# GpSimd subtracts each projection's weight tile in four instructions of a quarter of the columns

## The chip, the cores and the metric

The kernel runs on one core of one Trainium2 chip. The metric is the device time of one execution in microseconds, the median of several executions. The profile is of one execution of its own.

## The reference

Two transformer blocks on 1024 tokens of width 1024, all in float32:

```python
h = rmsnorm(x, g) * (1 + scale) + shift        # scale, shift, gate from a conditioning vector
x = x + gate1 * rmsnorm(windowed_gqa(h, w_qkv) @ w_o, g1)
x = x + gate2 * rmsnorm(swiglu(modulated(x), ffn_w_in, ffn_w_out), g2)
...
proj = h @ w_in                                # second block: mLSTM branch and latent attention branch
merged = g_m * (y_m @ w_branch_m) + g_a * (y_a @ w_branch_a)
x = x + gate1 * (merged @ w_out)
x = x + gate2 * moe(modulated(x))              # 32 experts, top 2
```

The change bears on the plain products among these: `@ w_o`, `@ ffn_w_out`, the latent part of `h @ w_in`, the gates and the two branch products, and `@ w_out`.

## The kernel before, in words

Activations lie transposed, with the 1024 tokens in the free dimension. A float32 product is made of three products of rounded operands: a tensor is split into `hi`, its value rounded to the type that TensorE takes in one pass, and `lo`, what the rounding left. TensorE adds `w_hi*hi`, `w_hi*lo` and `w_lo*hi` in PSUM.

**gemm (line 407)** makes such a product over a list of weight tiles. A tile has 128 partitions and 1024 columns (eight blocks of 128 rows of the weight), and 1408 columns in `ffo` (the FFN's output product, two tiles of half the rows for each 128 outputs). Each engine runs its own program, and they meet at semaphores:

- SyncE (line 463 and 464) loads raw tile s into one of two buffers, after `hi_made` and `lo_made` have both counted tile s-2, whose raw values lay there.
- ScalarE (line 505, `split`) waits for the load and for the product of tile s-2, and rounds the raw tile to `w_hi`.
- GpSimd (lines 550 to 557) waits for `w_hi` and writes `w_lo = raw - w_hi`, then counts `lo_made` up by one, on its last instruction for the tile.
- TensorE (line 604) waits once a tile for `lo_made`, then runs the tile's matmuls of 512 columns (line 612): 48 for a tile of 1024 columns, six for each block of 128 rows.

The first tile of a product is made elsewhere: by VectorE (line 576), by `FirstWeights` (lines 107, 111 and 115), or by `NextProduct` at the end of the product before (lines 135 and 140). GpSimd's instructions at line 555 are those of the other tiles. Which products there are, by their names in the profile, in order of time: `wo` (8 tiles), `ffo` twice (16 tiles each), `lat` (7 tiles), `ga` (16 tiles), `gm` (16 tiles), `go` (8 tiles). `ga` and `gm` alternate a tile that meets `h` and a tile that meets the branch's output.

Beside these, the activations are split as well. ScalarE rounds them (line 2117 or 2152) and VectorE subtracts (line 2122 and, in `ffo`, line 2191): `branch_s_lo = branch - branch_s_hi`, both inputs in SBUF. In `gm` the class LateHalves has VectorE finish the mLSTM branch first (line 2828) and then subtract eight tiles of 1024 columns in a row, while TensorE works on the first weight tile. In `wo` and `ffo` VectorE also runs chains of multiply-adds for the modulation (line 199), both inputs in SBUF.

`lat` opens with the class LastNorm, which writes the order out by hand. TensorE's queue (first_pair, lines 1469 to 1499) is: the sum of squares of y (line 1489); the products of two early blocks of h with weight tiles 0 and 1, each after `w_lo_made` of its tile (line 1477); the eight sums of squares of the new x (line 1493), as ScalarE delivers them (line 1518) from VectorE's updates (lines 1553 and 1555); the products of the six other early blocks; and then those of the second half of h, which need the norm (ScalarE 1521, VectorE's reciprocal 1558, then 1567, 1527, 1530, 1570). GpSimd makes `lat_w_lo` of tile 1 in this opening.

Of the kernel before, what the change touches and what calls it, by code (L numbers as in the profile page):

```python
# [15 lines left out]
F32 = mybir.dt.float32  # L16
# [4 lines left out]
ALU = mybir.AluOpType  # L21
# [96 lines left out]
class NextProduct:  # L118
# [18 lines left out]

    def on_pool(self, pool):
        pool.wait_ge(self.hi_made, 1)
        self.nc.gpsimd.tensor_tensor(self.lo, self.raw, self.hi.bitcast(F32), ALU.subtract).then_inc(self.lo_made, 1)  # L140

    def on_dve(self, dve):
        self.halves.subtract(dve, range(0, self.early))
# [263 lines left out]
def gemm(chip, name, w_dram, n_m, n_k, hi, lo, n, banks_read, on_act=None, on_dve=None, on_pool=None,  # L407
# [23 lines left out]
    def sums(u):  # L431
        return chip.psum[:, 2 * u:2 * u + nh, :].rearrange("p h t -> p (h t)")
# [18 lines left out]
    with nc.Block() as block:  # L451
        @block.sync
        def _(sp):
            sp.sem_inc(hi_made, 2 + ready)
            sp.sem_inc(lo_made, 2 + ready)
            if ready:
                sp.sem_inc(w_in[0], 16)
            if "sp" in start:
                start["sp"](sp)

            def load(s, slot):
                sp.wait_ge(hi_made, s + 1)
                sp.wait_ge(lo_made, s + 1)
                sp.dma_start(w_raw[:, slot, :], w_dram[ds(s), :, :].rearrange("m p n -> p (m n)")).then_inc(w_in[slot], 16)

            def body(j, is_last, steps):
                for v in range(steps):
                    load(per * j + v, v % 2)
                    if on_sp and v % chunks == chunks - 1:
                        on_sp(sp, j, v // chunks)  # L470

            def loaded_body():
                for v in range(1, per):
                    load(v, v % 2)
                    if first_sp and v == 1:
                        first_sp(sp)
                    if on_sp and v // chunks == 1 and v % chunks == 0:
                        on_sp(sp, 0, 0)
                if on_sp:
                    on_sp(sp, 0, 1)  # L480
                if second_sp:
                    second_sp(sp)

            if ready:
                loaded_body()
                with sp.Fori(1, n_pairs - 1) as j:
                    body(j, False, per)
                body(n_pairs - 1, True, tail)
            else:
                pairs(sp, body)  # L490
            if ahead:
                ahead.end_sp(sp)
            if following:
                sp.wait_ge(hi_made, per * (n_pairs - 1) + tail + 1)
                sp.wait_ge(lo_made, per * (n_pairs - 1) + tail + 1)
                following.on_sp(sp)
            if "sp" in end:
                end["sp"](sp)
# [39 lines left out]
        @block.gpsimd  # L538
        def _(pool):
            if "pool" in start:  # L540
                start["pool"](pool)

            def body(j, is_last, steps, first=False):
                for v in range(steps):
                    if first and v == 0:
                        if not ready:
                            pool.wait_ge(first_lo, 1)
                            pool.sem_inc(lo_made, 1)
                        continue
                    pool.wait_ge(hi_made, per * j + v + 3)  # L550
                    parts = 4 if chunks > 1 else 1
                    width = n_kc * P // parts
                    for part in range(parts):
                        cols = slice(part * width, (part + 1) * width)
                        last = nc.gpsimd.tensor_tensor(w_lo[:, v % 2, cols], w_raw[:, v % 2, cols], w_hi[:, v % 2, cols].bitcast(F32),  # L555
                                                       ALU.subtract)
                    last.then_inc(lo_made, 1)
                    if on_pool and v % chunks == chunks - 1:
                        u = v // chunks
                        on_pool(pool, j, u, sums(u), used, chunks * (2 * j + u + 1) + 2)  # L560

            body(0, False, per, first=True)
            with pool.Fori(1, n_pairs - 1) as j:
                body(j, False, per)
            body(n_pairs - 1, True, tail)
            if following:
                following.on_pool(pool)
            if "pool" in end:
                end["pool"](pool)
# [3004 lines left out]
def experts_programs(chip, raw, xg, h_tm_dram, sums_dram, more_rows, token_ids, slot_w, weights, in_blk, of_blk, combine):  # L3574
# [226 lines left out]
    def on_dve(dve, t_stored):  # L3801
# [57 lines left out]
        combine.on_dve(dve, psum_o)  # L3859

    return {"sp": on_sp, "pool": on_pool, "pe": on_pe, "act": on_act, "dve": on_dve}


# [372 lines left out]
```

## Time and profile before

| what | us |
|---|---|
| median of three executions | 3117.35 (3113.71 to 3119.39) |
| the profiled execution, its time | 3115.84 |
| the profiled execution, its span in the profile | 3114.1 |
| TensorE busy with matmuls | 2939.1 |
| GpSimd busy | 606.5 |

The span runs from the first to the last recorded instruction; 1.7 us of the execution's time lie around it. The profiled execution is 1.5 us under the median. TensorE's mean granted clock was 0.977 of full speed.

### The profile page before, as it was taken

What the parts mean: (1) busy time and instruction counts of PE and PEld (TensorE: products, weight loads), DVE (VectorE), ACT (ScalarE), POOL (GpSimd) and SP (SyncE); (2) the same over time, 40 slices, a digit from 0 to 9 for tenths busy, and PEclk for the clock granted to TensorE, in tenths of its full rate; (3) what the DMA queues carried; (4) which work ended last, traced back from release to release, by engine and by line L of the source; (5) the groups of instructions that cost most, each with busy time, mean ns of one, the idle gap of its engine ahead of it and who ended that gap; (6) DMA issues with size and microseconds to landing.
All of it is one profiled execution on the core that took longest, in us unless ns stands there. A gap on an engine that the chain in (4) does not pass through costs nothing. (4 is left out here: it accounts for less than half of the span.)

```text
span 3114.1 us, 39048 instructions
## 1 busy us (share of the span) xinstructions
PE 2939.1 (94%) x14127; PEld 2336.5 (75%) x14127; DVE 1843.4 (59%) x2953; ACT 1309.4 (42%) x2058; POOL 606.5 (19%) x398
## 2 busy tenths in 40 slices
PE   7999998999998979899999999999999997999999
PEld 4777775788887867677777788777868775888886
DVE  6444487778876567744444222443462325999997
ACT  4444343642223232434333312222131215999996
POOL 1111011000001545210000122112112211443443
PEclk9999999999999999999999999999999998999999
DMA  6100044564445755300000122001212224778774
GB/s 239 35 21 7 7 175 183 183 222 172 146 154 197 282 223 205 110 27 14 14 13 7 66 71 101 27 27 54 88 54 72 87 72 175 261 257 271 258 266 172
DMA packets 111130, 390.57 MB, mean 125 GB/s; under 512 B 22900, under 2 KB 29332, under 8 KB 99856
## 3 DMA queue, kind: packets, MB, share of 16 engines
q1 hardware_dynamic: 76872, 336.50, 29.7%
q10 hardware_dynamic: 16408, 35.79, 3.2%
q0 software_dynamic: 17712, 16.52, 2.4%
q8 instruction: 77, 1.26, 0.2%
q14 instruction: 61, 0.50, 0.1%
HBM read 393.66 MB, written 74.53 MB: 150 GB/s over the span
## 5 line engine op out<-in xcount | busy, mean ns | idle before, releaser
L612 PE MATMUL psum<-ff_g,ffo_w_split 128*128 128x512 f32 x1056 | 254.9, 401 | 31.4 <-POOL ffo_w_split L555 25.4
L612 PEld LDWEIGHTS psum<-ff_g,ffo_w_split 128*128 128x128 f32 x1056 | 202.2, 193 | 79.8 <-POOL ffo_w_split L555 30.6
L555 POOL TENSOR_TENSOR ffo_w_split<-ffo_w_raw,ffo_w_split 128x352 fp32r<-128x352 f32 x120 | 135.7, 1160 | 623.9 <-ACT ffo_w_split L505 623.9
L3806 DVE TENSOR_TENSOR ex_g_lo<-ex_g_raw,ex_g_hi 128x1024 fp32r<-128x1024 f32 x188 | 220.9, 1216 | 1.9 <-ACT ex_g_hi L3744 1.9
L898 PE MATMUL psum<-fi_t_sum_hi,fi_w_sum 128*128 128x512 f32 x704 | 220.2, 389 | 0.0
L3744 ACT CAST ex_g_hi<-ex_g_raw 128x1024 fp32r<-128x1024 f32 x188 | 192.0, 1054 | 2.7 <-PE psum L3688 2.7
L898 PEld LDWEIGHTS psum<-fi_t_sum_hi,fi_w_sum 128*128 128x128 f32 x704 | 132.2, 188 | 27.4
L3686 PE MATMUL psum<-ex_g_hi,ex_x_hi 128*128 128x512 f32 x376 | 151.2, 402 | 0.0
L3687 PE MATMUL psum<-ex_g_lo,ex_x_hi 128*128 128x512 f32 x376 | 147.4, 392 | 0.0
L3688 PE MATMUL psum<-ex_g_hi,ex_x_lo 128*128 128x512 f32 x376 | 147.4, 392 | 0.0
L898 PE MATMUL psum<-fi_t_sum_lo,fi_w_sum 128*128 128x512 f32 x352 | 136.9, 389 | 0.0
L1984 ACT ACTIVATE ba_probs<-ba_logits,ba_stats 128x385 f32<-128x385 f32 (+1 forms) x128 | 75.5, 590 | 140.2 <-DVE ba_stats L2024 138.6
L3646 POOL DMA_INDIRECT expert_sums<-ex_o,token_ids x46 | 86.8, 1887 | 224.7 <-DMA expert_sums<-ex_o,token_ids 175.8
L3811 DVE TENSOR_TENSOR ex_d_lo<-ex_d_raw,ex_d_hi 128x1024 fp32r<-128x1024 f32 x94 | 114.8, 1221 | 24.2 <-ACT ex_d_hi L3751 24.2
L959 ACT CAST fi_w_sum<-fi_sum 128x512 fp32r<-128x512 f32 x88 | 54.4, 622 | 173.7 <-PE psum L898 106.0
L2989 DVE SCALAR_TENSOR_TENSOR ml_wt<-psum,ml_ew 128x512 f32<-128x512 f32 (+3 forms) x48 | 26.3, 547 | 139.7 <-PE psum L3039 139.6
L3751 ACT CAST ex_d_hi<-ex_d_raw 128x1024 fp32r<-128x1024 f32 x94 | 99.0, 1053 | 3.9
L2018 DVE CUSTOM_DVE_ANT_0 ba_logits<-psum,ba_bias,ba_logits 128x384 f32<-128x384 f32 (+1 forms) x128 | 74.3, 580 | 30.6 <-issue 30.6
L2084 PE MATMUL psum<-ba_v,ba_pt 128*128 128x64 f32 x704 | 87.1, 273 | 0.3
L2421 ACT ACTIVATE la_pr<-psum,la_stats 128x128 f32<-128x128 f32 (+3 forms) x64 | 47.4, 740 | 94.0 <-DVE la_stats L2504 93.9
L2084 PEld LDWEIGHTS psum<-ba_v,ba_pt 128*128 128x128 f32 x704 | 85.0, 194 | 1.1 <-issue 1.1
L505 ACT CAST ffo_w_split<-ffo_w_raw 128x1408 fp32r<-128x1408 f32 x30 | 41.1, 1371 | 105.0 <-PE psum L612 42.8
(604 smaller groups left out, 7771.4 us busy)
## 6 DMA issues: line engine op xcount, KB each, us to landing
ex_g_raw<-in_w_experts_gu_dram SPq DMA_DIRECT2D x32, 2048.0 KB, 8.7
ex_d_raw<-in_w_experts_d_dram SPq DMA_DIRECT2D x32, 1024.0 KB, 7.7
fi_raw<-in_ffn_in_dram SPq DMA_DIRECT2D x22, 1024.0 KB, 5.4
ffo_w_raw<-in_ffn_out_dram SPq DMA_DIRECT2D x31, 704.0 KB, 5.7
wom_w<-in_mod_w_dram SPq DMA_DIRECT2D x8, 2048.0 KB, 8.0
fi_first_raw<-in_ffn_in_dram SPq DMA_DIRECT2D x22, 512.0 KB, 4.2
ff_g<-fi_g SPq DMA_DIRECT2D x44, 256.0 KB, 2.0
ml_raw<-in_w_ml_dram SPq DMA_DIRECT2D x16, 512.0 KB, 5.3
```

Source lines behind the costliest of these rows:

```text
L555: last = nc.gpsimd.tensor_tensor(w_lo[:, v % 2, cols], w_raw[:, v % 2, cols], w_hi[:, v % 2, cols].bitcast(F32), ALU.subtract)
L612: mm = nc.tensor.matmul(chip.psum[:, 2 * u + h, :], w[:, v % 2, k * P:(k + 1) * P], (a[u] if isinstance(a, tuple) else a)[:, c * n_kc + k, ...
L898: mm = mm_(self.result(name, j), w[:, part, k * P:(k + 1) * P], a[:, k, :], start=(k == 0 and p3 == 0), stop=(k == 3 and p3 == 2))
L2084: mm = nc.tensor.matmul(chip.psum[:, w % 2, 0:DH], pt[w // 2 % 2][:, w % 2, c * P:(c + 1) * P], vg[:, b0 + c, :], start=(c == 0), stop=(c ...
L3646: nc.gpsimd.indirect_dma_start(out=sums_dram[:, :], out_offset=bass.IndirectOffsetOnAxis(ap=token_ids[:, order[i]:order[i] + 1], axis=0), ...
L3686: nc.tensor.matmul(out, l_hi, r_hi, start=start, stop=False)
L3687: nc.tensor.matmul(out, l_hi, r_lo, start=False, stop=False)
L3688: return nc.tensor.matmul(out, l_lo, r_hi, start=False, stop=stop)
L3744: nc.scalar.copy(cols(g_hi, n), cols(raw.g_raw[i % 3], n)).then_inc(q["g_hi_made"], 1)
L3751: nc.scalar.copy(cols(d_hi, n), cols(raw.d_raw[i % 3], n)).then_inc(q["d_hi_made"], 1)
L3806: nc.vector.tensor_tensor(cols(g_lo, n), cols(raw.g_raw[i % 3], n), cols(g_hi, n).bitcast(F32), ALU.subtract).then_inc(q["g_lo_made"], 1)
L3811: nc.vector.tensor_tensor(cols(d_lo, n), cols(raw.d_raw[i % 3], n), cols(d_hi, n).bitcast(F32), ALU.subtract).then_inc(q["d_lo_made"], 1)
```

## The change

Every subtraction of a weight tile in `gemm`, and the one in `NextProduct`, is made by four instructions over a quarter of the columns each. `ffo`'s tiles in `gemm` (those with chunks over 1) were already made so. The semaphore is still counted up once a tile, by the last of the four.

```diff
@@ NextProduct.on_pool
         pool.wait_ge(self.hi_made, 1)
-        self.nc.gpsimd.tensor_tensor(self.lo, self.raw, self.hi.bitcast(F32), ALU.subtract).then_inc(self.lo_made, 1)
+        width = self.raw.shape[1] // 4
+        for part in range(4):
+            cols = slice(part * width, (part + 1) * width)
+            last = self.nc.gpsimd.tensor_tensor(self.lo[:, cols], self.raw[:, cols], self.hi[:, cols].bitcast(F32), ALU.subtract)
+        last.then_inc(self.lo_made, 1)
@@ gemm, block.gpsimd
                     pool.wait_ge(hi_made, per * j + v + 3)
-                    parts = 4 if chunks > 1 else 1
+                    parts = 4
                     width = n_kc * P // parts
```

## Rows read from the trace of the kernel before

**Rows 1.** The page: span, and busy time of each engine
```profile
span 3114.1 us, 39048 instructions
PE 2939.1 (94%) x14127; PEld 2336.5 (75%) x14127; DVE 1843.4 (59%) x2953; ACT 1309.4 (42%) x2058; POOL 606.5 (19%) x398
```

**Rows 2.** The chain that ended last, its first piece: start us, us, what
```profile
2562.99 1.79 PE psum L3309 x2
```

**Rows 3.** Line 555 alone, two products: duration ns min/median/max, first and last start us
```profile
L555 POOL TENSOR_TENSOR gm_w_lo<-gm_w_raw,gm_w_hi x15: 2388/2390/3340, 2297.6 to 2444.9; 128x1024 fp32r<-128x1024 f32 x15
L555 POOL TENSOR_TENSOR wo_w_lo<-wo_w_raw,wo_w_hi x7: 2391/2771/2937, 421.7 to 492.8; 128x1024 fp32r<-128x1024 f32 x7
```

**Rows 4.** Timeline, TensorE where it waited for GpSimd: gm, lat tile 1, lat tile 2
```profile
2300.38 0.78 PE L612 MATMUL psum<-branch_s_hi,gm_w_hi 128*128 128x512 f32 x1 [3.56 <-POOL gm_w_lo L555]
1280.97 0.79 PE L1477 MATMUL psum<-h_hi,lat_w_hi 128*128 128x512 f32 x1 [1.06 <-POOL lat_w_lo L555]
1317.01 0.30 PEld L612 LDWEIGHTS psum<-h_hi,lat_w_hi 128*128 128x128 f32 x2 [0.38 <-POOL lat_w_lo L555]
```

**Rows 5.** Timeline, tiles whose subtraction ends nearest to TensorE's start: ga 5, wo 3
```profile
1779.73 2.40 POOL L555 TENSOR_TENSOR ga_w_lo<-ga_w_raw,ga_w_hi 128x1024 fp32r<-128x1024 f32 x1 [13.62 <-ACT ga_w_hi L505]
1783.25 0.62 PE L612 MATMUL psum<-branch_s_hi,ga_w_hi 128*128 128x512 f32 x2
...
449.49 2.77 POOL L555 TENSOR_TENSOR wo_w_lo<-wo_w_raw,wo_w_hi 128x1024 fp32r<-128x1024 f32 x1 [12.55 <-ACT wo_w_hi L505]
450.04 2.77 DVE L199 SCALAR_TENSOR_TENSOR wom_acc<-wom_w,act_c,wom_acc 128x512 f32<-128x512 f32 x1
454.91 0.72 PE L612 MATMUL psum<-band_out_s_hi,wo_w_hi 128*128 128x512 f32 x2
```

**Rows 6.** Timeline of ffo: quarters of 352 columns, VectorE idle, then beside its subtractions
```profile
1004.51 3.65 POOL L555 TENSOR_TENSOR ffo_w_split<-ffo_w_raw,ffo_w_split 128x352 fp32r<-128x352 f32 x4 [2.29 <-ACT ffo_w_split L505]
986.04 4.94 POOL L555 TENSOR_TENSOR ffo_w_split<-ffo_w_raw,ffo_w_split 128x352 fp32r<-128x352 f32 x4 [490.90 <-ACT ffo_w_split L505]
986.04 0.93 POOL L555 TENSOR_TENSOR ffo_w_split<-ffo_w_raw,ffo_w_split 128x352 fp32r<-128x352 f32 x1 [490.90 <-ACT ffo_w_split L505]
988.78 1.42 DVE L2191 TENSOR_TENSOR ff_g<-ff0g_raw,ff_g 128x512 fp32r<-128x512 f32 x1
```

**Rows 7.** Timeline of gm's opening: GpSimd and VectorE
```profile
2297.59 2.74 POOL L555 TENSOR_TENSOR gm_w_lo<-gm_w_raw,gm_w_hi 128x1024 fp32r<-128x1024 f32 x1 [77.27 <-ACT gm_w_hi L505]
2300.29 3.34 POOL L555 TENSOR_TENSOR gm_w_lo<-gm_w_raw,gm_w_hi 128x1024 fp32r<-128x1024 f32 x1
2295.77 2.35 DVE L2122 TENSOR_TENSOR branch_s_lo<-branch,branch_s_hi 128x1024 fp32r<-128x1024 f32 x2
2298.04 3.37 DVE L2122 TENSOR_TENSOR branch_s_lo<-branch,branch_s_hi 128x1024 fp32r<-128x1024 f32 x1
2293.50 13.48 DVE L2122 TENSOR_TENSOR branch_s_lo<-branch,branch_s_hi 128x1024 fp32r<-128x1024 f32 x8
```

**Rows 8.** Stretches with PE busy (x) and PEclk: restarts of TensorE after an idle time
```profile
2300.40:2303.90 3.50, 3.50 (x8) 0.51 0.40 150
2468.70:2474.70 6.00, 5.96 (x14) 0.52 0.76 285
991.00:996.60 5.60, 5.56 (x13) 0.51 0.38 130
1165.70:1170.80 5.10, 5.10 (x12) 0.52 0.83 260
```

**Rows 9.** Timeline of lat's opening: GpSimd, VectorE, and the end of line 1493
```profile
1278.47 2.44 POOL L555 TENSOR_TENSOR lat_w_lo<-lat_w_raw,lat_w_hi 128x1024 fp32r<-128x1024 f32 x1 [18.22 <-ACT lat_w_hi L505]
1278.72 2.74 DVE L1555 TENSOR_TENSOR x_res<-x_res,ln_t 128x512 f32<-128x512 f32 x1
1290.79 0.63 ACT L1518 ACTIVATE ln_sq<-x_res 128x512 f32<-128x512 f32 x1 [0.70 <-DVE x_res L1555]
1292.89 0.69 ACT L1521 ACTIVATE ln_rstd<-psum,eps 128x512 f32<-128x512 f32 x1 [1.47 <-PE psum L1493]
```

## The prediction

> **What bounds the kernel now.** I read the page first. TensorE is busy for 2939.1 of 3114.1 us, and GpSimd, the one engine whose work changes, for 606.5 [rows 1]. So GpSimd matters only where TensorE waits for it, or where it holds up an engine that TensorE waits for. The chain that ended last says nothing here: its first piece is at 2562.99 [rows 2], behind the last of the changed subtractions, so the places must be found by the waits.
>
> The view of line 555 gives 50 subtractions of 1024 columns (15 each in `ga` and `gm`, 7 each in `wo` and `go`, 6 in `lat`), most of 2.39 us, some longer [rows 3]. Line 140 adds one in `go` and one of 1408 columns in `ffo`. That makes 52 subtractions cut in four, and 156 more instructions.
>
> TensorE waits for `lo_made` once a tile, so the question is how long before TensorE's start each subtraction ends. I went over all 50 and found three with no slack [rows 4]: `gm` tile 1 (TensorE idle 3.56 us), `lat` tile 1 (1.06 us), and `lat` tile 2, where only the weight load shows a wait (0.38 us). Next come `ga` tile 5, which ends at 1782.13 for a start at 1783.25, 1.1 us of slack, and `wo` tile 3, with 454.91 - 452.26 = 2.65 us [rows 5]. The other 45 have over 3 us.
>
> **A quarter alone.** `ffo` already shows quarters: four of 352 columns took 3.65 us, 0.91 each, where 1024 columns take 2.39 [rows 6, 3]. That is (2.39 - 0.91)/672 = 2.2 ns a column, so a quarter of 256 columns costs 0.91 - 96 x 2.2 ns = 0.70 to 0.71 us, and a tile 2.84 instead of 2.39: **+0.45 us** with VectorE idle.
>
> **A quarter beside VectorE.** The same four quarters took 4.94 us beside VectorE's subtractions [rows 6]. The first took 0.93, and the other three follow at (4.94 - 0.93)/3 = 1.34 us each, with one VectorE subtraction of 512 columns, stretched to 1.42 us, in each: the engines take turns. With whole tiles there is one turn: in `gm` GpSimd's second tile ends 2303.63 - 2300.33 = 3.30 us behind the first. VectorE's pace there is (2298.04 - 2295.77)/2 = 1.13 us for an operation of 1024 columns, so the tile itself holds the way for 3.30 - 1.13 = 2.17 us [rows 7], a quarter of it for 0.54, and a quarter of 352 for 0.75. What is left of the 1.34 us in `ffo`, 0.60, is VectorE's turn with 512 columns. So **each cut lets one more VectorE operation go ahead of the tile's end**. That is the cost of this change, wherever VectorE has a queue of operations with two inputs in SBUF.
>
> The Trainium skill, SBUF — State Buffer, section Who interferes with whom, says that a VectorE instruction with two SBUF inputs and a GpSimd instruction that reads SBUF lock each other out for the whole instruction. The turns agree, but not the whole instruction: the 3.30 us are less than 2.39 for a tile alone and 1.22 for VectorE's operation (the pair ends at 2298.12, the second starting at 2296.90), which make 3.61. What it gives taken to the letter is the second rival below.
>
> **gm tile 1.** The subtraction starts at 2297.59 and waits 2.74 - 2.39 = 0.35 us for the VectorE operation under way. VectorE still has four of its eight operations to go, the next from 2298.04 [rows 7]. Now: first quarter 0.35 + 0.71 = 1.06, then three quarters, each behind one VectorE operation, 3 x (1.13 + 0.54) = 5.01; 6.07 together instead of 2.74: **+3.35 us**, all of it TensorE's wait. Behind the wait, TensorE's queue of `gm` shifts as a whole. The second tile ends near 2307.5 for a start at 2316, and SyncE's load of tile 3, behind the same semaphore, leaves 3.4 us later, where ScalarE takes that tile only at 2313 and later.
>
> **The clock behind it.** After the wait TensorE ran for 3.5 us at a granted clock of 0.51, the level of 1.2 GHz, before it rose to 2.4 GHz. After the other long idle times the same took 6.0, 5.6 and 5.1 us [rows 8]. The wait becomes 6.9 us. I take the mean of the four, 5.05 us, 1.55 more than here, and half of that is lost: **+0.8 us** (bounds 0 and 1.25).
>
> **lat tile 1.** Starts at 1278.47, beside VectorE's 16 updates of 512 columns, the second of which it holds to 2.74 us [rows 9]. Now 0.71 + 0.05 and 3 x (0.60 + 0.54) = 4.18 instead of 2.44: **+1.75 us** of wait. Does it pass on? TensorE's next work is the early products and then line 1493; the last square was ready at 1290.79 + 0.63 = 1291.42 and the sum 1.47 us later, with no idle time of TensorE in between, so TensorE and VectorE end this stretch together. VectorE neither gains nor loses: it gets its first turn 1.6 us sooner and pays it back in three more turns (4 x 0.54 = 2.16 against 2.17). TensorE is 1.75 later, the root of line 1521 (1292.89) with it, and the norm and both later groups of products hang on these. All 1.75 stay.
>
> **lat tile 2.** VectorE is idle there, so +0.45, less the 0.05 us by which it was early: **+0.4 us**.
>
> **Covered, at nothing.** `ga` tile 5: VectorE idle, +0.45 against 1.1 of slack; if the cover were gone it would cost that 0.45. `wo` tile 3: at most 4 x (0.54 + 0.60) + 0.2 = 4.8 instead of 2.77, so +2.0 against 2.65; at worst it costs nothing, and the six others of `wo` have over 5. `ga` tile 1, beside VectorE too, has over 4 us of slack, and can lose no more than `gm`'s 3.35. `go` and the rest of `gm`, `ga` and `lat`: +0.45 against 4.5 and more. `NextProduct`: the `go` tile has 8.6 us before its use; the 1408 columns at 1109 hold VectorE's queue, which ends that product, for as long in four turns as in one, to 0.1 us. SyncE's loads leave 0.45 us later each, for a use some 5 us behind their landing.
>
> **Sum:** 3.35 + 0.8 + 1.75 + 0.4 = +6.3 us. On the profiled execution's 3115.84 that makes 3122.1; on the median, 1.5 higher, **3123.6**. I count 0.2%, 6.2 us, as the least that a measurement of this kernel tells from no change. The forecast lies on that line.
>
> **Rivals.**
> - *GpSimd's quarters run through.* If the next quarter, already queued, took the way before VectorE, each tile would cost +0.45 alone: `gm` 0.45, `lat` 0.45 + 0.4, no more clock than now. +1.3 us, **3118.7**. Against it: the strict alternation in `ffo` [rows 6]. For it: nothing but that 256 columns were never tried beside operations of 1024.
> - *Turns of whole instructions*, nothing overlapping. A turn costs 1.22 + 0.71 in `gm` and 0.68 + 0.71 in `lat` (0.68 is 1.42 less the 0.74 that it was held): 1.06 + 3 x 1.93 = 6.85, +4.1; 0.76 + 3 x 1.39 = 4.93, +2.5; with 0.4 and 0.8, +7.8 us, **3125.2**. Against it: the 3.30 us above. (This is the Trainium skill's rule to the letter, SBUF — State Buffer, Who interferes with whom.)
> - *Not slower: VectorE sets the pace of `wo`.* There a whole tile stops the modulation chain's multiply-add for 2.17 us at once, a row of 2.77 us [rows 5], and `wo`'s median of 2771 ns says that at least four of seven tiles meet it [rows 3]; say five. Quarters hold the way for 0.54 us at a time, and the chain can run between them. At best a tile costs it one quarter: 5 x (2.17 - 0.54) = 8.1 us back, **3115.5** with the 6.3 above. It decides where TensorE waits for VectorE's sums in `wo`; TensorE shows no such wait,.
>
> **How the numbers follow.** Forecast 0.72, run through 0.14, whole turns 0.09, not slower 0.05. The forecast's own spread (clock 0 to 1.25, and the executions, which lie up to 5.7 us apart) puts it as often under +6.2 as over: 0.36 each. Slower: 0.36 + 0.09 = 0.45. Same: 0.36 + 0.14 + 0.02 = 0.52, the 0.02 from the last rival. Faster: its other 0.03. The range goes from under run through, 3118, to whole turns with the clock's upper bound (+8.3) and 3 us of spread between executions, 3129.
>
> **What would show it.** In the changed kernel's profile: quarters of 0.71 us alone; in `gm` four quarters from 2297.6 over 6.1 us, their starts 1.67 us apart with one VectorE subtraction of some 1.75 us between, and TensorE's wait at 6.9 us; in `lat` a wait of 2.8 us and line 1521 at 1294.6; `lat` tile 2 with 0.4 us more; no new wait for GpSimd in `wo`, `ga` or `go`. Wrong it would be if two quarters followed each other while VectorE has a subtraction waiting, if line 1521 stayed at 1292.9, or if `wo`'s tiles grew shorter.

## The result, and the profile after

The median of 20 executions is 3125.94 us, and 3118.52 us for 20 of the kernel before beside them: a ratio of 1.0021 (95% interval 1.0011 to 1.0030), which is +6.5 us with an interval from 3.4 to 9.4. The forecast was 3123.6, in a range from 3118 to 3129. The single executions of each kernel lie up to about 20 us apart. The profiled execution took 3125.69 us.

The page of the changed kernel begins with these lines:

```profile
span 3124.0 us, 39204 instructions
...
PE 2947.4 (94%) x14127; PEld 2343.4 (75%) x14127; DVE 1817.1 (58%) x2953; ACT 1310.2 (42%) x2058; POOL 658.4 (21%) x554
```

The instructions are 156 more than before, and GpSimd's busy time is up by 51.9 us against [rows 1]. VectorE's is down by 26 us. That is no gain in time: an operation that GpSimd holds counts as busy. Line 3098's operation in `gm` (3102 now), for one, lasted 2.96 us beside a whole tile and lasts 1.30 now.

The view of GpSimd's line (559 now), for the two products of [rows 3]: duration ns min/median/max, first and last start.

```profile
L559 POOL TENSOR_TENSOR gm_w_lo<-gm_w_raw,gm_w_hi x60: 724/735/1724, 2302.0 to 2455.7; 128x256 fp32r<-128x256 f32 x60
L559 POOL TENSOR_TENSOR wo_w_lo<-wo_w_raw,wo_w_hi x28: 741/1183/1720, 426.6 to 500.4; 128x256 fp32r<-128x256 f32 x28
```

A quarter alone lasts 0.735 us and starts 0.70 us after the one before. In `wo`, beside VectorE's chain, the median quarter takes 1.18.

Timeline, TensorE where it waited for GpSimd, the answers to [rows 4]:

```profile
2308.20 0.80 PE L616 MATMUL psum<-branch_s_hi,gm_w_hi 128*128 128x512 f32 x1 [6.97 <-POOL gm_w_lo L559]
1287.79 0.79 PE L1481 MATMUL psum<-h_hi,lat_w_hi 128*128 128x512 f32 x1 [2.82 <-POOL lat_w_lo L559]
1322.98 0.30 PEld L616 LDWEIGHTS psum<-h_hi,lat_w_hi 128*128 128x128 f32 x2 [0.80 <-POOL lat_w_lo L559]
```

3.56 became 6.97, 1.06 became 2.82, and 0.38 became 0.80. Timeline of `gm`'s opening, GpSimd and VectorE, beside [rows 7]:

```profile
2302.03 1.12 POOL L559 TENSOR_TENSOR gm_w_lo<-gm_w_raw,gm_w_hi 128x256 fp32r<-128x256 f32 x1 [77.27 <-ACT gm_w_hi L509]
2303.11 1.70 POOL L559 TENSOR_TENSOR gm_w_lo<-gm_w_raw,gm_w_hi 128x256 fp32r<-128x256 f32 x1
2304.78 1.70 POOL L559 TENSOR_TENSOR gm_w_lo<-gm_w_raw,gm_w_hi 128x256 fp32r<-128x256 f32 x1
...
2302.49 1.75 DVE L2126 TENSOR_TENSOR branch_s_lo<-branch,branch_s_hi 128x1024 fp32r<-128x1024 f32 x1
2304.16 1.74 DVE L2126 TENSOR_TENSOR branch_s_lo<-branch,branch_s_hi 128x1024 fp32r<-128x1024 f32 x1
```

The starts are 1.67 us apart on both engines (2303.11 and 2304.78; 2302.49 and 2304.16): one VectorE operation in each gap. The fourth quarter ends at 2308.14, 6.11 us behind the start of the first.

`lat`'s opening, beside [rows 9]: the four quarters, one of them, a VectorE operation of 512 columns between two, and the root.

```profile
1283.33 4.41 POOL L559 TENSOR_TENSOR lat_w_lo<-lat_w_raw,lat_w_hi 128x256 fp32r<-128x256 f32 x4 [18.72 <-DVE lat_w_lo L580]
1284.31 1.17 POOL L559 TENSOR_TENSOR lat_w_lo<-lat_w_raw,lat_w_hi 128x256 fp32r<-128x256 f32 x1
1284.81 1.21 DVE L1557 TENSOR_TENSOR ln_t<-ff_y,ln_rstd_y 128x512 f32<-128x512 f32 x1
1298.42 0.69 ACT L1525 ACTIVATE ln_rstd<-psum,eps 128x512 f32<-128x512 f32 x1 [2.09 <-PE psum L1497]
```

The touched stretches, each from starts and ends in the two timelines:

| stretch | before, us | after, us | change | predicted |
|---|---|---|---|---|
| `gm`, first to last matmul | 179.81 | 183.07 | +3.26 | +3.35, and 0.8 by the clock |
| `lat`, first product to the root | 14.60 | 15.07 | +0.47 | +1.75 |
| `lat`, root to tile 2 | 24.12 | 24.57 | +0.45 | +0.4 |

(The root is ScalarE's instruction of line 1521, 1525 now.) They make +4.2 us, and yet the two spans differ by 9.9. Most of the rest lies where no changed instruction is. Stretches of attention (columns: busy us of PE, PEld, DVE, ACT, POOL, then PEclk, DMA share, GB/s), the first of the kernel before, the second of the changed one:

```profile
112.70:196.30 83.60, 80.37 (x490) 62.98 (x489) 39.27 (x195) 39.11 (x108) 9.29 (x6) 0.98 0.06 20
```

```profile
112.60:200.30 87.70, 84.66 (x489) 66.74 (x489) 39.53 (x195) 39.46 (x108) 9.30 (x6) 0.92 0.06 19
```

It is the same work 4.1 us slower at a granted clock of 0.92 instead of 0.98. Over the eleven profiles of the experiments TensorE enters `wo`, ahead of every changed instruction, between 417.3 and 430.9 us. So two spans cannot be subtracted for an effect of this size. The waits and the stretches can: behind the same subtractions the waits repeat to 0.1 us, and `lat`'s opening to 0.3 with the short wait and 0.8 with the long one.

### The profile page after: what moved, and what is told of

It reads as the page before. It is cut to its first block and busy times, and to the rows that moved or that the text cites. A ratio compares the mean times of both kernels' runs of the same rounds, so it can differ in the third digit from the quotient of the medians.

```text
span 3124.0 us, 39204 instructions
## 1 busy us (share of the span) xinstructions
PE 2947.4 (94%) x14127; PEld 2343.4 (75%) x14127; DVE 1817.1 (58%) x2953; ACT 1310.2 (42%) x2058; POOL 658.4 (21%) x554
## 5 line engine op out<-in xcount | busy, mean ns | idle before, releaser
L559 POOL TENSOR_TENSOR gm_w_lo<-gm_w_raw,gm_w_hi 128x256 fp32r<-128x256 f32 x60 | 53.3, 920 | 178.3 <-ACT gm_w_hi L509 178.3
```

## The experiments

The code shown is cut to the lines that matter. Times are ratios to the kernel before, with a 95% interval, from 12 executions of the new kernel unless one is named; each run has one profile.

**Which stretch costs what (e1, e2).** The first two cut the tiles of one product alone.

```diff
-                    parts = 4 if chunks > 1 else 1
+                    parts = 4 if chunks > 1 or name == "gm" else 1
```

This is e1; e2 has `"lat"` in place of `"gm"`.

> Quarters in gm's 15 tiles only; all other projections as before. Turns theory (each cut lets one more VectorE operation ahead of the tile's end): gm tile 1 takes 6.1 us and not 2.7, TensorE waits 6.9 to 7.0 us for it and not 3.6, gm's stretch from the last matmul ahead of the wait to the last of gm is 171.9 us and not 168.6; in lat TensorE waits 1.1 us. Time +3.3 us (+0.1%). Rival, own cost of a quarter only: gm's wait 4.0 us, +0.5 us. Rival, the loss lies in stretches that the change does not touch: gm as before.

Measured: ratio 1.0017 (1.0002 to 1.0031). `gm` took 182.96 us from its first to its last matmul, 3.15 more than before; from the last matmul ahead of the wait, as in the expectation, it is 171.83 against 168.65. The waits of TensorE for GpSimd in that run (us in total, times, longest):

```profile
PE psum L612 <- POOL gm_w_lo L555: 7.0, 1, 7.0
PE psum L1477 <- POOL lat_w_lo L555: 1.1, 1, 1.1
```

> Quarters in lat's 6 tiles only. Turns theory: lat tile 1 takes 4.4 us and not 2.4, TensorE waits 2.8 us and not 1.1. What passes on is open: if all of it does, the stretch from TensorE's first product of lat (line 1477) to the root of line 1521 is 16.4 us where before had 14.6; if the clock, which is low there in any case, gives most of it back, 15.1 as after. Tile 2 adds 0.45 in either case. Time +0.9 (given back) to +2.2 us (all passed on). Own cost of a quarter only: wait 1.5 us, time +0.9.

Measured: ratio 1.0002 (0.9989 to 1.0015). The first product to the root took 15.22 us, root to tile 2 24.53, and `gm` 179.82. The same view:

```profile
PE psum L612 <- POOL gm_w_lo L555: 3.6, 1, 3.6
PE psum L1477 <- POOL lat_w_lo L555: 2.8, 1, 2.8
PE psum L612 <- POOL lat_w_lo L555: 0.4, 1, 0.4
```

Each cut lengthens the wait where it is made, and not the other one. `lat`'s opening costs 0.6 to 0.9 us here, not 1.75.

**Quarters everywhere but at the places without slack (e3, and again e11).**

```diff
-                    parts = 4
+                    parts = 1 if name == "lat" or (name == "gm" and first) else 4
```

> As after, but gm's tile 1 and all six tiles of lat are subtracted whole: 131 of the 156 extra instructions stay. Turns theory with slack elsewhere: TensorE waits 3.6 us in gm and 1.1 in lat, as before, and the time is that of before (ratio 1.000, -0.1% to +0.1%), 6.5 us under after. Rival, the change costs by its instructions or by what it does to VectorE in all products: it keeps most of after's +0.2%.

> The kernel of e3 once more, since its 1.0008 with an interval of 0.12% to both sides leaves open whether quarters at places with slack cost anything. Turns theory: 1.000. By instructions or by VectorE: 1.0015 or more. Together with e3 the mean should be known to 0.09%.

Measured: 1.0008 (0.9996 to 1.0020), and in the second go 1.0001 (0.9987 to 1.0016). (135 extra instructions stay, not 131: POOL x533 on the page.) The waits were 3.6 and 1.1 us again. The mean, 1.0005, leaves quarters with slack at under 0.15%, or 4.6 us, which alone would not be little. The traces narrow it: `gm` took 179.80 and 179.68 us, `lat`'s opening 14.35 both times, root to tile 2 24.13, and TensorE waits for no other of these tiles.

**VectorE out of the way (e4).** In `gm` its fifth subtraction waits for GpSimd's tile.

```diff
-        super().on_dve(dve)
+        self.subtract(dve, range(0, 4))
+        dve.wait_ge(self.weights_lo, 4)
+        self.subtract(dve, range(4, self.n_k))
```

`weights_lo` is `gemm`'s `lo_made`, which stands at 4 when tile 1 is done.

> As after, but in gm VectorE starts its fifth subtraction of the branch only when GpSimd has made w_lo of tile 1. Turns theory: with nobody to take turns with, gm's tile 1 takes 2.8 us, or 3.2 where the fourth VectorE operation is still under way, TensorE waits 3.6 to 4.0 us and not 7.0, and gm's stretch is back at 169 us; lat as after. Time +1.5 to +2.7 us on before. Own cost of quarters: no change against after (wait 7.0 us), for the cost would not hang on VectorE. The held VectorE operations end at about 2305, where TensorE needs the first of them at about 2307, so the hold itself costs nothing.

Measured, in the timeline: four quarters in 3.16 us, not 6.11, and the wait at 3.98.

```profile
2316.97 3.16 POOL L561 TENSOR_TENSOR gm_w_lo<-gm_w_raw,gm_w_hi 128x256 fp32r<-128x256 f32 x4 [77.27 <-ACT gm_w_hi L511]
2320.17 5.08 DVE L2128 TENSOR_TENSOR branch_s_lo<-branch,branch_s_hi 128x1024 fp32r<-128x1024 f32 x3 [2.66 <-POOL gm_w_lo L561]
2320.19 0.79 PE L618 MATMUL psum<-branch_s_hi,gm_w_hi 128*128 128x512 f32 x1 [3.98 <-POOL gm_w_lo L561]
```

The subtractions are the same as in the changed kernel and only what VectorE does beside them differs, so the turns are the cause and a quarter's own cost is the small part (3.16 against 2.74). The time cannot show it: 1.0015 (1.0005 to 1.0026) is +4.7 us with an interval from 1.6 to 8.1, which holds the +1.5 to +2.7 that I expected, but for its low end, and the changed kernel's +6.5 as well. In this profile `gm` took 181.46 us and not some 180.2, for TensorE stayed at half clock for 6.0 us behind the wait (columns: PE busy, PEclk, DMA share, GB/s):

```profile
2320.20:2326.20 6.00, 6.00 (x14) 0.50 0.30 87
```

Then the same hold in the kernel before, with whole tiles (e7):

> The kernel before, with VectorE's fifth subtraction of the branch in gm held until GpSimd has made w_lo of tile 1. Turns theory: GpSimd was first in line anyway, so its tile takes 2.7 us and TensorE waits 3.6 us, as before: holding VectorE is worth something only against cuts (7.0 to 4.0 us in the run with quarters).

Measured: GpSimd's tile 2.74 us, TensorE's wait 3.60, as without the hold (one execution, 3119.79 us). A hold mends only what the cuts broke.

**More and fewer pieces (e5, e6)**: `parts = 2` and `parts = 8` in `gemm` in place of 4, `ffo` left at 4.

> As after with two instructions of 512 columns for each tile (ffo stays at four). Turns theory: one turn more than whole tiles, not three. gm's tile 1: 0.35 + 1.27, then one turn of 1.13 + 1.09, 3.8 us together, TensorE's wait 4.7 us (3.6 whole, 7.0 in four). lat tile 1: 1.3 + 0.6 + 1.09 = 3.0 us, wait 1.6 us. Own cost of an instruction only: gm 2.9 us, wait 3.7.

> As after with eight instructions of 128 columns. Turns theory: VectorE has four operations left in gm, so four turns of 1.13 + 0.27 us and three eighths alone of 0.42: 0.35 + 0.42 + 5.6 + 1.3 = 7.7 us, wait 8.5 us (saturating: 3.6, 4.7, 7.0, 8.5 for one, two, four and eight pieces). If turns had no end it would be 0.8 + 7 x 1.4 = 10.6 us. lat tile 1: 0.5 + 7 x 0.87 = 6.6 us, wait 5.1 us, of which a part comes back by the clock. lat tile 2: +1.0. ga tile 5 with 1.1 us of slack and wo tile 3 with 2.65 us are used up: 0 to 1 us of wait each. Time +8 to +12 us (1.0026 to 1.0038).

Two pieces: waits of 4.68 us in `gm` (its tile in 3.86) and 1.65 in `lat`; one execution, 3118.7 us. Eight pieces: ratio 1.0032 (1.0016 to 1.0048), `gm`'s tile in 7.65 us, and these waits:

```profile
PE psum L616 <- POOL gm_w_lo L559: 8.5, 1, 8.5
PE psum L1481 <- POOL lat_w_lo L559: 5.2, 1, 5.2
PE psum L616 <- POOL ga_w_lo L559: 1.4, 1, 1.4
PE psum L616 <- POOL lat_w_lo L559: 1.0, 1, 1.0
```

The waits in `gm` run 3.6, 4.7, 7.0, 8.5 for one, two, four and eight pieces. The last step is small because VectorE has only four operations left: the second to fifth piece last 1.43 us each, the last three 0.45. The new wait in `ga` is at tile 1, not at tile 5 as expected:

```profile
1748.70 0.50 PE L616 MATMUL psum<-branch_s_hi,ga_w_hi 128*128 128x512 f32 x1 [1.41 <-POOL ga_w_lo L559]
```

Tile 1 is made beside VectorE's queue and took 7.35 us where a whole one took 2.58; tile 5, with VectorE idle, took 3.38 and kept 0.1 us of its slack. `wo` shows no wait, where up to 1 us was expected.

**A better version (e8, and again e9).** In the kernel before, VectorE makes `w_lo` of tile 1 itself in `gm` and in `lat`; GpSimd only passes the count on.

```diff
...
+    def second_on_dve(dve):
+        dve.wait_ge(hi_made, 4)
+        nc.vector.tensor_tensor(w_lo[:, 1, :], w_raw[:, 1, :], w_hi[:, 1, :].bitcast(F32), ALU.subtract).then_inc(first_lo, 1)
...
+                    if first and v == 1 and vector_second:
+                        pool.wait_ge(first_lo, 2 - ready)
+                        pool.sem_inc(lo_made, 1)
+                        continue
...
```

> The kernel before, but VectorE makes w_lo of tile 1 itself in gm (between its fourth and fifth subtraction) and in lat (after that of tile 0): 1.2 us where GpSimd takes 2.7 and 2.4, and no lock of the other engine. gm: TensorE's wait 2.6 to 2.9 us and not 3.6. lat: wait near 0.2 us and not 1.1, VectorE's updates end 0.5 to 1 us earlier; of that the stretch to the root of line 1521 gains 0 to 1 us, for the clock is low there. Time -1 to -2 us, ratio 0.9994 to 0.9997, under what the rounds can tell.

> The kernel of e8 once more, to see whether its gain is one of the kernel or of the executions. The trace of e8 has the gain at two places: gm's wait 2.45 us and not 3.6, and 13.7 us from lat's first product to the root where the kernel before took 14.4 to 14.6: 1.9 us together, a ratio of 0.9994. The 0.998 of e8 lies at the edge of what that allows, so this run should come out between 0.998 and 1.000.

Measured: 0.9980 (0.9967 to 0.9993), and in the second go 0.9983 (0.9970 to 0.9996). In the traces `gm`'s wait is 2.45 and 2.57 us, and `lat`'s first product to the root takes 13.66 and 13.43 us. These account for 1.9 and 2.0 us (against 3.56, and 14.44 in the mean), while the two ratios have their middle at 6 and 5 us, with intervals that begin at 2.2 and 1.3. Faster is shown, by 0.04 to 0.33%; that the places found account for all of it is not.

The third (e10) takes e8 and cuts GpSimd's remaining tiles in four:

> VectorE makes w_lo of tile 1 in gm and lat, and GpSimd makes all other tiles in four instructions. Turns theory: quarters do nothing where there is slack, so gm's wait (2.5 us) and lat's opening (13.7 us) are as in e8, and only lat tile 2 pays its 0.45 us. Ratio 0.9996 (-1.4 us). Rival (156 or so more instructions on GpSimd, or VectorE stopped more often, cost by themselves): e9 plus something near after's 0.2%.

Measured: 0.9988 (0.9972 to 1.0003); `gm`'s wait 2.54 us, the opening 13.44, root to tile 2 24.54 against 24.14 in e8. Only this last one pays. The ratio's interval holds both 1 and e8's 0.9980, so the time separates it from neither.

## Why the prediction was right

**The places.** Three tiles without slack were named, and they are the three at which the changed kernel waits longer. The slack of `ga` tile 5 shrank from 1.1 to 0.7 us and that of `wo` tile 3 from 2.65 to 1.85, both still slack. What the prediction overlooked is `ga` tile 1. Beside VectorE's queue its four quarters took 4.96 us where the whole tile took 2.58, and the slack went from 4.87 to 1.01 us; 1.5 us of that is TensorE, which came to the tile sooner in this profile. It held here, and in e6 it did not. The working's +0.45 for the rest of `gm` and `ga` is also too little where VectorE is at work (every other tile of `gm` took 3.81 us, not 2.84), which slack of 2.4 us and more covers. That the cost lies at the three places fits e3 and e11, whose mean leaves under 0.15% for all the others.

**The turns.** The working gave 6.07 us for `gm`'s tile, with starts 1.67 us apart, and 4.18 for `lat`'s. Measured were 6.11, 1.67 and 4.41. The waits were to be 6.9 and 2.8, and were 6.97 and 2.82. In `lat` two small errors cancel: the first quarter took 1.01 us, not 0.76, and GpSimd began 0.2 us sooner, against TensorE's first product, than in the profile that the working stands on (in all eight other profiles in which GpSimd makes this tile, too). The rivals on the turn fall: quarters that run through (a wait of 4.0), and turns of whole instructions (1.93 apart). e4 shows the mechanism by itself, and e5 and e6 that it follows the number of pieces and of VectorE's operations left.

**What of lat's wait passes on** was mis-sized. "All 1.75 stay" failed: 0.47 stayed. The stretch from TensorE's restart to the end of line 1493 shows why (PE busy, PEclk, DMA share, GB/s), the kernel before and then the changed one:

```profile
1281.00:1292.80 11.80, 11.80 (x26) 0.76 0.22 75
```

```profile
1287.80:1298.40 10.60, 10.60 (x26) 0.86 0.31 105
```

The same 26 matmuls took 1.2 us less, since less of them ran at 1.2 GHz. The last weight load at half clock began 7.2 us after `lat`'s first product in the changed kernel and 7.5 us after it in the one before, though TensorE had waited 1.76 us longer in between. A wait in a stretch at half clock is partly free, because the matmuls that it holds back would have been slow. Over the profiles the opening takes 14.35 to 14.60 us with the short wait (five of them) and 15.07, 15.22 and 15.82 with the long one, in the mean +0.9 us. The step of the working that failed is the last one, that a later TensorE moves the root by the whole wait.

Beside the clock there is some slack, too. In three of the five with the short wait (14.35 each) TensorE waited 0.2 us for the last squares, and the root followed ScalarE's last square by 1.21 to 1.22 us; in the kernel before, where TensorE trailed, by 1.47. With two pieces (e5) the wait is 0.6 us longer and the opening again 14.34, so nothing passed on; with eight (e6) it is 4.1 us longer and the opening 17.75, 3.3 over the mean of 14.44. So of waits that are 0.6, 1.8 and 4.1 us longer, some 0.7 to 0.8 us were absorbed each time, against the means with the short wait and with the long one.

**The clock behind gm's wait** was put at +0.8 and measured nothing in this profile: the stretch at 0.53 is 3.4 us long where before had 3.5.

```profile
2308.20:2311.60 3.40, 3.40 (x8) 2.69 (x9) 1.02 (x1) 0.00 (x0) 3.40 (x4) 0.53 0.44 154
```

In the ten profiles in which GpSimd makes tile 1 it lasts 3.2 to 4.0 us behind the short wait, and 3.4, 3.1, 4.9, 5.7 and 6.1 behind waits of 7.0, 7.0, 8.5, 4.7 and 4.0. Its length does not follow the wait's. (Behind the waits of 2.5 us in e8, e9 and e10 it ends after 4.0, 4.9 and 4.2.) From the restart to its last matmul `gm` takes 165.1 us with the short wait, and 0.1 less, 0.2 less, and 0.7, 1.0 and 1.25 us more in these five. That is close to half of what the stretch is longer, as the working had it. The bounds of 0 and 1.25 held to 0.2 us. The +0.8 was not seen behind either wait of 7.0 us, and its reason, a longer stretch behind a longer wait, fails.

**The sum.** With +3.2, +0.9 and +0.45 the touched stretches make 4.6 us, less than the 6.3 forecast and inside the interval of 3.4 to 9.4. The other 1.9 us of the +6.5 are placed by nothing here; they may be chance. So part of the good fit of 6.3 with 6.5 is luck. The forecast of 3123.6 also stood on a median of 3117.35, and the kernel before had 3118.52 beside the changed one. The rival of VectorE's pace in `wo` fell: its first to last matmul took 95.8 us before and 95.3 after, and over all profiles 95.75 to 95.83 without pieces there and 95.27 to 95.85 with them, where the rival wanted 8 us back.

## What to carry to other kernels

Two engines that lock each other out take turns by instruction. Cutting one engine's work in n pieces lets the other put up to n - 1 more of its own between them, as long as it has them queued. So do not cut the work that is waited for. (To cut the other engine's work instead was not tried.) An engine with 19% busy time can still set the time at a few places: find those with no slack, and price the change there alone. TensorE's largest waits for GpSimd are not at the tiles changed here, but in `ffo`, whose tiles the kernel before already cuts in four. Its own row (us in total, times, longest):

```profile
PE psum L612 <- POOL ffo_w_split L555: 25.4, 12, 8.7
```

Whether whole tiles or VectorE would win some of that back was not tried. An effect of 0.2% is read from waits and stretches that repeat to tenths of a us, not from the difference of two spans.

## What was not expected of the hardware

The turns are not always fair. With VectorE making tile 1 (e8), GpSimd's whole tile 2 was issued at 2305.01, 0.41 us into a VectorE operation, and got no turn until VectorE's queue was empty, though three of the four start after it in the trace:

```profile
2305.01 6.47 POOL L567 TENSOR_TENSOR gm_w_lo<-gm_w_raw,gm_w_hi 128x1024 fp32r<-128x1024 f32 x1 [79.27 <-ACT gm_w_hi L513]
```

```profile
2304.60 4.62 DVE L2135 TENSOR_TENSOR branch_s_lo<-branch,branch_s_hi 128x1024 fp32r<-128x1024 f32 x4
2305.73 3.49 DVE L2135 TENSOR_TENSOR branch_s_lo<-branch,branch_s_hi 128x1024 fp32r<-128x1024 f32 x3
```

6.47 us is its own 2.39 and 4.1 of waiting, and e9 (6.45) and e10 (a first quarter of 4.80) show the same. In the kernel before, tile 1 was issued 0.69 us into such an operation (2297.59 against 2296.90) and came next, as in the seven other profiles in which GpSimd makes it and VectorE's queue runs on. The Trainium skill says in SBUF — State Buffer, Who interferes with whom: "Issue order, not op shape, decides who blocks." These rows disagree, for operations issued later went first. An early arrival alone does not explain it: in the kernel before, `wo` tile 3 [rows 5] was issued at 449.49, 0.23 us into the VectorE operation shown next, and got its turn behind it.

```profile
449.26 0.75 DVE L199 SCALAR_TENSOR_TENSOR wom_acc<-wom_w,act_c,wom_acc 128x512 f32<-128x512 f32 x1
```

What decides stays open. Here it cost nothing, for TensorE came to that tile at 2317.43, 5.95 us behind its end.
